# Differential attention's steps spread over two more projection units, and four reorderings around it

## The chip, the cores and the metric

The kernel runs on one core of a Trainium2 chip. The metric is the device time of one execution in microseconds. The kernel before took 1341.87 us (median of 3 runs, 1341.06 to 1343.11). One further execution was recorded by the hardware profiler; all rows below come from that one.

## The reference, cut to what matters

Two layers. In each, 128 context tokens and 512 latent tokens (five tiles of 128, tile 0 being the context) are normalised, modulated by a conditioning vector, and projected by one wide matrix into the inputs of four mixers (A gated convolution, B grouped attention, C retention, D differential attention). Each mixer's output is gated, projected back and merged:

```python
shift, scale, gate = adaln_params(c, w_ada[l], b_ada[l])
h = rms_norm(xs, norm_gain[l]) * (1.0 + scale[:, None]) + shift[:, None]
z = h @ p["w_in"]
# D: dk, dq, dv are columns of z
p = jax.nn.softmax(s, axis=-1)
a = (p[:, :, 0] - lam * p[:, :, 1]).astype(v.dtype)
o_d = jnp.einsum("bhqs,bshe->bqhe", a, v)
merged = sum(gates_i * (y_i @ p["w_branch"][i]))
xs = xs + gate[:, None] * (merged @ p["w_out"])
```

## The kernel before, in words

Every large product is made of three passes in fp32r: both operands are split into a high part (rounded by ScalarE) and a low part (the remainder, subtracted by VectorE), and TensorE adds high by high, low by high and high by low. A *unit* is one output tile of such a product, three passes of eight matmuls (L1691 for 256 columns, L1689 for two chunks of 256, L1693 for feature-major tiles).

The order of all work is one list, made by `make_plan`. Each engine walks this list and does its own part of every step, so that the list order is the order on every engine's in-order queue, and semaphores join the engines. The weights come in chunks of 256 columns (1 MB) through two raw slots `w_raw`; ScalarE rounds a chunk in four or five pieces (step `split`, L1041), VectorE makes the low parts (step `lowpart`, L1287). A load for a slot is issued by SyncE as soon as the low parts of the chunk that was in it are done.

The first stretch (up to about 41 us): the conditioning weights `w_ada` are multiplied, transposed back (step `adat`, L1745) and reduced to scale and shift; the first token tile is modulated in four quarters (step `hquarter`: ScalarE L1060 and its rounding L1068, VectorE L1352 and the low part L1358); then the key projection of D begins with tile 0, `ztok` with destination `dk` (L1691). The later token tiles are turned, modulated and rounded one after the other (`hturn`), with key and query units between.

The steps of D's attention (`query_groups`) are 48 groups: for every tile and head a score product into the bank S (step `map`, L1800), its maximum on VectorE (L1485, L1488), its exponentials on ScalarE (L1183), the combination of the two softmaxes, transposes of the probabilities through the bank TP (step `pt`, L1809), the product with the values, and transposes of the result (`oturn`, `yturn`). Queries reach TP by step `turn` (L1780) and are taken out by ScalarE (L1166). `spread` interleaves those groups with a list of main work, so that each group follows an equal share of the main work's columns (`columns` counts them). Before, the main work for D is `units(p2) + p3` (the value projection, three feature projections and the gates of branch A), and `p4`, the 16-step projection of B's keys, values and queries, follows without D beside it; `ysplits("D")` come behind its first pass.

The conditioning of the rest (the gates of layer 0 and all of layer 1) is not done on TensorE: loads of `w_ada` (step `asplit`) go through the same two raw slots, hosted by chosen weight chunks; for each, VectorE makes eight multiply-adds into `ada_sum` (step `adav`, L1312 and L1314) and TensorE turns the sum (`adas`). A condition `host` in `make_plan` chooses the chunks; sixteen loads are placed in order, twelve of them in layer 0.

POOL loads the cached keys and values of D (L886, L887) in front of its part of the statistics of tile 2 in layer 0.

The rule that places a side group, which the prediction uses:

```python
total = sum(columns(x) for m in main for x in m)
while at < len(side) and ends[at] * total <= done * ends[-1]:
    out += side[at]
    at += 1
```

Of the kernel before, what the change touches and what calls it, by code (L numbers as in the profile page):

```python
# [24 lines left out]
NT = 5  # L25
# [11 lines left out]
CONV_END = ((5, 0, 0), (11, 0, 1), (11, 1, 0), (13, 1, 1))  # L37
A_SPLIT = (17, 22)
KEY_ROOM = 1.3
B_FROM = 12  # L40
M0_AT = 228
M1_AT = 0
RET_FROM = 31
# [7 lines left out]
A_BG, A_CG, A_IN, A_GATE = 0, 256, 512, 768  # L51
B_Q, B_KV, B_GATE = 1024, 1280, 1536
C_Q, C_K, C_V, C_GATE = 1792, 2048, 2304, 2560
D_Q, D_K, D_V, D_GATE = 2816, 3072, 3328, 3584


# [59 lines left out]
def query_groups(l, br):  # L116

    rows = []
    g = 0
    parts = 2 if br == "D" else 1  # L120
    for t in range(NT):
        for h in range(4):
            if br == "D" and h % 2 == 0:
                rows.append((g, 6, [Step("cat", l=l, br=br, what="q", t=t, part=h // 2)]))
                rows.append((g + 1, 0, [Step("turn", l=l, br=br, what="q", t=t, part=h // 2)]))
            if br == "B" and h == 0:
                turned = Step("turn", l=l, br=br, what="q", t=t, part=0)
                rows.append((g + 1, 0, [turned]))
                rows.append((g + 1, 9 + (t > 0), [Step("qlow", l=l, br=br, t=t, of=turned)]))
            if br == "D" and t > 0:  # L130
                rows.append((g + 2, 9, [Step("map", l=l, br=br, t=t, h=h, comps=[0])]))
                rows.append((g + 3, 9, [Step("map", l=l, br=br, t=t, h=h, comps=[1])]))
                e = g + 3
                g += 2
            else:
                rows.append((g + 2, 9, [Step("map", l=l, br=br, t=t, h=h, comps=list(range(parts)))]))
                e = g + 2
                g += 1
            rows.append((e + 1, 10, [Step("comb", l=l, br=br, t=t, h=h)]))
            e += 2 if br == "B" or t == 0 else 3  # L140
            rows.append((e, 2, [Step("pt", l=l, br=br, t=t, h=h)]))
            if h == 3 and (br == "B" or t == 0):
                rows.append((e + 1, 1, [Step("pv", l=l, br=br, t=t, h=h, comps=[0, 1])]))
            elif h % 2 and br == "D" and t > 0:
                rows.append((e + 1, 1, [Step("pv", l=l, br=br, t=t, h=h, comps=[h // 2])]))
            if h == 3 and br == "D":
                rows.append((e + 2, 3, [Step("oturn", l=l, br=br, t=t)]))
                rows.append((e + 3, 11, [Step("onorm", l=l, br=br, t=t, part=0)]))
                rows.append((e + 5, 11, [Step("onorm", l=l, br=br, t=t, part=1)]))
                rows.append((e + 7, 3, [Step("yturn", l=l, br=br, t=t)]))  # L150
    return staged(rows)
# [25 lines left out]
def make_plan():  # L177
# [13 lines left out]
    for l in range(DEPTH):  # L191
# [3 lines left out]
        def ysplits(br):  # L195
            return [Step("ysplit", l=l, br=br, half=h) for h in range(2)]
# [85 lines left out]
        body = []  # L282

        flat = lambda groups: [s for g in groups for s in g]
        if l == 0:
# [14 lines left out]
            first = pieces(p1[0][0])  # L300
            for piece in first:
                piece.k = 1
            body += [p1[0][0]] + [Step("xfirst", l=0, t=2)] + quarter(2) + first[:2] + quarter(3) + first[2:]
            second = Step("hturn", l=0, t=1, part=1)
            body += [Step("lowpart", of=piece) for piece in first[:2]] + [second] + [Step("lowpart", of=piece) for piece in first[2:]]
            body += [Step("hround", l=0, t=1, of=second), Step("hstat", l=0, t=2), Step("xscale", l=0, t=2)]
# [32 lines left out]
            m[bg + at] = m[bg + at] + [Step("convend", l=l, b=b, half=h)]  # L339
        for at, part in zip(A_SPLIT, ysplits("A")):  # L340
            m[bg + at] = m[bg + at] + [part]
        body += spread(m, query_groups(l, "D"))

        p4[0] = p4[0] + ysplits("D")
        for t in range(NT + 1):
            body += flat(p4[3 * t:3 * t + 3])
            body += [Step("vec", l=l, br="B", t=i, part=p) for i, p in (((t - 2, 1), (t - 1, 0)) if t < NT - 1 else ((2, 1), (3, 0)) if t == NT else ()) if i >= 0]
        m = units(p4b) + p5
        m[0] = [("chunk", p4b[0][0], 1, 1)] + m[0][1:]
        for i, t, part in ((0, NT - 2, 1), (1, NT - 1, 0), (5, NT - 1, 1)):  # L350
            m[i] = m[i] + [Step("vec", l=l, br="B", t=t, part=part)]
        keys = key_groups(l, "B")
        body += flat(m[:B_FROM]) + spread(m[B_FROM:], keys + query_groups(l, "B"), lambda g: KEY_ROOM if g < len(keys) else 1)

        u = p6 + units(p6b)
        u[0] = u[0] + ysplits("B")
        body += flat(u[:RET_FROM])
        body += spread(u[RET_FROM:] + p7, retention_groups(l))

        u = p8  # L360
        u[0] = ysplits("C") + [Step("gate_out", l=l)] + u[0]
        for t in range(NT):
            u[14 + 40 * t] = u[14 + 40 * t] + [Step("xload", l=l, t=t)]
        for c in range(2):
            u[200 + 22 * c] = u[200 + 22 * c] + [Step("gate_in", l=l, c=c)]
        u[M0_AT] = u[M0_AT] + [Step("msplit", l=l, t=0)]
        body += flat(u)
        u = p9
        outs = [u[3 * i + 2][0] for i in range(2 * NT + 2)]
        for i, s in enumerate(outs):  # L370
# [33 lines left out]
    for e in plan:  # L404
        if isinstance(e, tuple):
            _, c, delay, gap, *now = e

            host = (c.src == "w_in" and c.col in (C_K, C_V, C_GATE)) or c.branch == 1 or \
                (c.branch == 2 and c.col % DM) or (c.branch == 3 and c.col % DM == 3 * CW) or \
                (c.src == "w_out" and c.col == CW)  # L410
            if later and host:
# [241 lines left out]
def build(nc, t_in, t_out, x_mid, gate_rows):  # L653
    plan = make_plan()
    ctx = ExitStack()
    with ctx:
# [219 lines left out]
        def _(pool):  # L876
# [3 lines left out]
            for s in plan:  # L880
                if s.kind == "hstat":
                    if s.t == (0 if s.l else 2):

                        if s.l > 0:
                            pool.wait_ge(to_done, s.before["to"])
                        pool.dma_start(kc[:, :], t_in["cache_diff_k"][0, s.l].rearrange("t h c d -> t (h c d)")).then_inc(cache_in, 16)  # L886
                        pool.dma_start(zv[:, NT, :], t_in["cache_diff_v"][0, s.l].rearrange("t h d -> t (h d)")).then_inc(cache_in, 16)  # L887
                if s.kind == "ztok" and s.t == 0:
# [332 lines left out]
        def _(dve):  # L1221
# [32 lines left out]
            for s in plan:  # L1254
# [92 lines left out]
                elif k == "hquarter":  # L1347
                    j = s.part
                    if j == 0:
                        dve.wait_ge(tp_done, 1)  # L1350
                    dve.wait_ge(mod_done, j + 1)
                    V.tensor_scalar(hf[0][:, (2 * j + 1) * P:(2 * j + 2) * P], TP[:, (j + 4) * P:(j + 5) * P], gs[:, 2 * j + 1, 0:1],  # L1352
                                    mod[:, 0, 2 * j + 1, 0:1], ALU.mult, ALU.add).then_inc(h_half if j == 3 else hq_dve, 1)
                    if j == 3:
                        dve.wait_ge(hh_done, 1)
                    else:
                        dve.wait_ge(hq_hi, j + 1)
# [1 line left out]
                                          h_hi[:, 2 * j:2 * j + 2, 0:P].bitcast(F32), ALU.subtract)  # L1359
                    ins.then_inc(hl_done if j == 3 else dve_step, 1)  # L1360
                    steps[0] += j < 3
                elif k == "hturn" and (s.l, s.t) != (0, 0):
                    dve.wait_ge(tp_done, s.tp + 1)
                    dve.wait_ge(mod_done, s.l + 4)
                    done = s.l * NT + s.t
# [265 lines left out]
        def _(pe):  # L1631
# [17 lines left out]
            for s in plan:  # L1649
                k = s.kind  # L1650
                if k in ("pass", "ztok", "zfeat", "gate", "out"):
# [4 lines left out]
                        k = "main"  # L1656
                    if i == 0 and seg[0] == 0 and s.bank_free:
                        pe.wait_ge(big_evac if s.bank_free[0] == "act" else out_evac, s.bank_free[1])
                    if s.kind == "ztok" and s.dest in ("dk", "dq"):
                        pe.wait_ge(hl_done if i else hh_done, NT * s.l + s.t + 1)  # L1660
                    elif s.kind == "out":
                        pe.wait_ge(ml_done if i else mh_done, NT * s.l + s.t + 1)
                    else:
                        pe.wait_ge(hl_done, NT * (s.l + 1))
# [10 lines left out]
                    else:  # L1675
                        toks = slice(P, TOK) if s.kind == "gate" else slice(s.half * HALF, (s.half + 1) * HALF)
                        c = slice(s.blk * P, (s.blk + 1) * P)
                        order = [(w_hi, h_hi), (w_hi, h_lo), (w_lo, h_hi)]
                    a, b = order[i]
                    if i == 2 and s.piece0 is None:  # L1680
                        pe.wait_ge(lo_done, s.pieces)
                    elif i == 2 and seg[0] == 0:
                        pe.wait_ge(lo_done, s.piece0 + 1)
                    for kt in range(*seg):
                        first, last = i == 0 and kt == 0, i == 2 and kt == KT - 1
# [242 lines left out]
```

## Time and profile before

| | |
|---|---|
| median of 3 runs | 1341.87 us (1341.06 to 1343.11) |
| the profiled execution | 1340.36 us, its span 1338.6 us, 1.8 us outside the span |
| TensorE matmul busy | 1309.8 us, 98% of the span |
| VectorE, ScalarE, POOL busy | 876.9, 555.3, 79.6 us |
| mean granted TensorE clock | 0.997 |

The profile page gives busy times by engine, the span in slices, the chain of work that ended last, and groups of instructions by line. The trace can be asked for the waits of one engine, for instructions in order of time (the timeline), and for busy times in a stretch. In the timeline a bracket holds the idle time of the engine just before an instruction and what released it. Matmul ends are modelled; consecutive matmuls overlap in it.

### The profile page before, as it was taken

The numbers are of one execution on the slowest core, as the hardware profiler recorded it, in microseconds if no ns is written. First come the engines' busy times: TensorE is split into PE (matmuls) and PEld (weight loads), VectorE is DVE, ScalarE is ACT, GpSimd is POOL, SyncE is SP. The second block draws the span as 40 slices with busy tenths as digits, with TensorE's granted clock in tenths as the row PEclk, the third lists the DMA queues.
The fourth block names the chain that finished last, engine by engine and source line by source line (L and its number), as shares of the span: only waits on it lengthen the run. The fifth ranks groups of instructions, "written<-read, shape, count | busy, mean of one in ns | idle before, by whom it ended". The sixth has DMA issues, their size and how long they took to land.

```text
span 1338.6 us, 23459 instructions
## 1 busy us (share of the span) xinstructions
PE 1309.8 (98%) x7901; PEld 1129.9 (84%) x7901; DVE 876.9 (66%) x1741; ACT 555.3 (41%) x1208; POOL 79.6 (6%) x99
## 2 busy tenths in 40 slices
PE   5999999999999999999999999999999999999997
PEld 2899988888888987888889999888988899778886
DVE  3686776457774588866875667754766756764355
ACT  1675665334553322223354565542455423222241
POOL 1000000010000001100010000001100000011000
PEclk9999999999999999999999999999999999999999
DMA  9422221123023333364442212122221153214322
GB/s 344 163 65 70 76 78 34 55 79 97 32 64 99 107 111 103 113 203 150 155 148 64 68 42 78 40 64 79 79 72 33 36 165 115 79 40 127 126 79 79
DMA packets 102389, 127.61 MB, mean 95 GB/s; under 512 B 4140, under 2 KB 84744, under 8 KB 102280
## 3 DMA queue, kind: packets, MB, share of 16 engines
q1 hardware_dynamic: 98088, 112.47, 26.0%
q0 software_dynamic: 4192, 13.65, 3.4%
q8 instruction: 73, 1.20, 0.4%
q14 instruction: 36, 0.29, 0.1%
HBM read 119.80 MB, written 6.31 MB: 94 GB/s over the span
## 4 chain that ended last, share of the span: by engine, by line
PE 94%; DVE 2%; issue 1%; ACT 1%; DMA 1%; SPq 0%; POOL 0%; DVEq 0%; ACTq 0%; POOLq 0%
PE G L1693 40%; PE G L1689 21%; PE G L1691 9%; PE BK L1715 7%; PE TO L1823 3%; PE TP L1809 3%; PE S L1800 2%; PE BK L1713 2%; PE TP L1780 1%; PE S L1802 1%; PE S L1803 1%; PE BK L1737 1%; DMA early_raw<-in_w_ada 1%; PE TO L1842 1%; PE TP L1768 1%
## 5 line engine op out<-in xcount | busy, mean ns | idle before, releaser
L1287 DVE TENSOR_TENSOR w_lo<-w_raw,w_hi 128x512 fp32r<-128x512 f32 x312 | 207.4, 687 | 78.2 <-ACT w_hi L1041 77.4
L1693 PE MATMUL G<-h_hi,w_hi 128*128 128x512 f32 (+1 forms) x960 | 210.4, 356 | 0.0
L1693 PE MATMUL G<-h_hi,w_lo 128*128 128x512 f32 (+1 forms) x960 | 209.6, 355 | 0.0
L1693 PE MATMUL G<-h_lo,w_hi 128*128 128x512 f32 (+1 forms) x960 | 206.9, 354 | 0.0
L1041 ACT ACTIVATE w_hi<-w_raw 128x512 fp32r<-128x512 f32 x312 | 182.6, 623 | 45.1 <-DMA w_raw<-in_w_branch 19.9
L1693 PEld LDWEIGHTS G<-h_lo,w_hi 128*128 128x128 f32 x960 | 162.5, 188 | 18.8
L1693 PEld LDWEIGHTS G<-h_hi,w_lo 128*128 128x128 f32 x960 | 162.1, 188 | 18.3
L1693 PEld LDWEIGHTS G<-h_hi,w_hi 128*128 128x128 f32 x960 | 161.0, 188 | 17.8 <-issue 0.3
L1183 ACT ACTIVATE work<-S,neg_max 128x640 f32<-128x640 f32 (+1 forms) x120 | 85.2, 710 | 119.8 <-DVE neg_max L1488 108.5
L1689 PE MATMUL G<-w_hi,h_lo 128*128 128x512 f32 x416 | 105.8, 392 | 0.0
L1689 PE MATMUL G<-w_hi,h_hi 128*128 128x512 f32 x416 | 104.8, 392 | 0.1
L1689 PE MATMUL G<-w_lo,h_hi 128*128 128x512 f32 x416 | 104.6, 390 | 0.0
L1488 DVE TENSOR_REDUCE neg_max<-S 128x1 f32<-128x640 f32 x96 | 78.7, 820 | 19.6 <-PE S L1803 13.7
L1689 PEld LDWEIGHTS G<-w_lo,h_hi 128*128 128x128 f32 x416 | 77.7, 188 | 16.2 <-issue 0.3
L1689 PEld LDWEIGHTS G<-w_hi,h_lo 128*128 128x128 f32 x416 | 77.2, 188 | 16.0 <-DVE h_lo L1605 0.3
L1689 PEld LDWEIGHTS G<-w_hi,h_hi 128*128 128x128 f32 x416 | 76.6, 188 | 15.9 <-ACT w_hi L1041 0.6
L1314 DVE SCALAR_TENSOR_TENSOR ada_sum<-w_raw,cond_w,ada_sum 128x512 f32<-128x512 f32 x112 | 79.0, 747 | 7.6 <-DMA w_raw<-in_w_ada 5.5
L1190 ACT ACTIVATE work<-TP 128x640 f32<-128x640 f32 (+1 forms) x80 | 49.6, 620 | 59.1 <-PE TP L1809 58.5
L1136 ACT ACTIVATE work<-G 128x512 f32<-128x512 f32 x40 | 23.8, 596 | 100.2 <-PE G L1693 65.7
L1136 ACT ACTIVATE tg<-G 128x512 f32<-128x512 f32 x40 | 23.8, 595 | 89.4 <-PE G L1693 62.7
L1691 PE MATMUL G<-w_hi,h_hi 128*128 128x256 f32 x384 | 55.7, 287 | 2.8 <-ACT h_hi L1068 2.5
L1691 PE MATMUL G<-w_hi,h_lo 128*128 128x256 f32 x384 | 55.2, 287 | 0.1
(268 smaller groups left out, 1838.6 us busy)
## 6 DMA issues: line engine op xcount, KB each, us to landing
w_raw<-in_w_mgate SPq DMA_DIRECT2D x32, 1024.0 KB, 5.4
w_raw<-in_w_in SPq DMA_DIRECT2D x29, 1024.0 KB, 5.4
w_raw<-in_w_ada SPq DMA_DIRECT2D x17, 1024.0 KB, 5.2
w_raw<-in_w_branch SPq DMA_DIRECT2D x32, 256.0 KB, 5.8
w_raw<-in_w_out SPq DMA_DIRECT2D x8, 1024.0 KB, 5.1
early_raw<-in_w_ada SPq DMA_DIRECT2D x6, 1024.0 KB, 10.8
work<-gate_rows POOLq DMA_DIRECT2D x4, 512.0 KB, 4.1
za<-in_x_prompt POOLq DMA_DIRECT2D x2, 512.0 KB, 8.8
```

Of the source, the lines that this page charges most:

```text
L1041: nc.scalar.activation(w_hi[:, s.n % 2, a:b, :], raw_rows(s), ACT.Copy).then_inc(hi_done, 1)
L1136: nc.scalar.activation(tgs[s.tg % 2], g[:, :], ACT.Tanh, scale=0.5).then_inc(big_evac, 1)
L1183: nc.scalar.activation(dst, src, ACT.Exp, bias=neg_max[:, col:col + 1], accum_out=e_sum[:, col:col + 1]).then_inc(exp_done, 1)
L1190: nc.scalar.activation(p_slot(s), TP[:, 0:n], ACT.Copy).then_inc(tp_evac, 1)
L1287: V.tensor_tensor(w_lo[:, s.n % 2, a:b, :], raw_rows(s), w_hi[:, s.n % 2, a:b, :].bitcast(F32), ALU.subtract).then_inc(lo_done, 1)
L1314: V.scalar_tensor_tensor(out=ada_sum[:, c, :], in0=row, scalar=w, in1=ada_sum[:, c, :], op0=ALU.mult, op1=ALU.add).then_inc(ada_added, 1)
L1488: V.tensor_reduce(neg_max[:, col:col + 1], S[:, :].rearrange("p (a n) -> p a n", a=2)[:, :, 0:HALF], AX.XY, ALU.max, negate=True).then_inc ...
L1689: ins = mm(g[:, :].rearrange("p (c n) -> p c n", c=2), a[:, kt, t], b[:, 0:2, kt, :], start=first, stop=last)
L1691: ins = mm(g[:, 0:CW], a[:, kt, t], b[:, w, kt, :], start=first, stop=last)
L1693: ins = mm(g[:, 0:toks.stop - toks.start], a[:, w, kt, c], b[:, kt, toks], start=first, stop=last)
L1715: ins = mm(BK[:, :], a[:, w, KT + kt, c], b[:, kt, P:TOK], start=first, stop=last)
L1809: ins = nc.tensor.transpose(TP[:, i * P:(i + 1) * P], e_slot(s.e_at[0])[:, i * P:(i + 1) * P], ident)
```

## The change

1. `spread` for D now gets `m + p4[:D_OVER]` with `D_OVER = 6`: two more units (six entries) of the projection behind it. `ysplits("D")` move to the seventh entry of `p4`. The vector steps of B inside `p4` keep their places.
2. In the groups of D, the query turn of tile 1, heads 0 and 1, moves within its group from the front to behind the score product.
3. In the first stretch of layer 0, the first two `split` pieces move in front of the third quarter, and the VectorE low parts of quarters 2 and 3 become a step of their own (`hqlow`) behind the quarters.
4. POOL's loads of D's cached keys and values in layer 0 wait for the last piece of the first weight chunk.
5. The key projection of D in layer 0, tiles 2 to 4, adds its three products in the order high by high, high by low weight, low by high.
6. The hosts of the conditioning loads: the last gate chunk of branch A and the chunk `B_KV` are added, the first two gate chunks of branch B are dropped.

`B_OVER` and `C_OVER` are 0 and `X_AT` is 14, so that those lines do what they did.

```diff
-                rows.append((g + 1, 0, [Step("turn", l=l, br=br, what="q", t=t, part=h // 2)]))
+                rows.append((g + 1, 9.5 if t == 1 and h == 0 else 0, [Step("turn", l=l, br=br, what="q", t=t, part=h // 2)]))
...
-            body += [p1[0][0]] + [Step("xfirst", l=0, t=2)] + quarter(2) + first[:2] + quarter(3) + first[2:]
+            body += [p1[0][0]] + [Step("xfirst", l=0, t=2)] + first[:2] + quarter(2) + quarter(3) + first[2:]
+            body += [Step("hqlow", l=0, part=j) for j in (2, 3)]
...
-        body += spread(m, query_groups(l, "D"))
-
-        p4[0] = p4[0] + ysplits("D")
...
+        body += spread(m + p4[:D_OVER], query_groups(l, "D"))
+        p4[D_OVER] = p4[D_OVER] + ysplits("D")
+        body += flat(p4[D_OVER:])
...
-            host = (c.src == "w_in" and c.col in (C_K, C_V, C_GATE)) or c.branch == 1 or \
+            rest = chunks[chunks.index(c):]
+            ahead = [x.branch for x in rest[1:3]]
+            host = (c.src == "w_in" and c.col in HOSTS) or (c.branch == 0 and ahead[0] is None) or (c.branch == 1 and 2 in ahead) or \
...
                         if s.l > 0:
                             pool.wait_ge(to_done, s.before["to"])
+                        else:
+                            pool.wait_ge(first_in[3], 16)
...
+                if k == "hquarter" and s.part < 2 or k == "hqlow":
+                    j = s.part
...
+                    low_last = s.kind == "ztok" and s.dest == "dk" and s.l == 0 and s.t >= 2
+                    term = (0, 2, 1)[i] if low_last else i
                     if s.kind == "ztok" and s.dest in ("dk", "dq"):
-                        pe.wait_ge(hl_done if i else hh_done, NT * s.l + s.t + 1)
+                        pe.wait_ge(hl_done if term == 1 or i == 2 else hh_done, NT * s.l + s.t + 1)
```

## Rows read from the trace of the kernel before

**Rows 1.** The page: busy us and share of the span, by engine.

```profile
PE 1309.8 (98%) x7901; PEld 1129.9 (84%) x7901; DVE 876.9 (66%) x1741; ACT 555.3 (41%) x1208; POOL 79.6 (6%) x99
```

**Rows 2.** Waits of PE: line, releaser, us in total, times, longest.

```profile
PE S L1800 <- ACT work L1183: 1.8, 4, 0.6
PE TP L1809 <- ACT q_stack L1166: 1.4, 2, 0.7
PE TO L1830 <- DVE gy L1549: 0.9, 1, 0.9
```

**Rows 3.** Busy by stretch: length, PE, PEld, DVE, ACT, POOL, clock, DMA, GB/s.

```profile
37.00:40.40 3.40, 3.40 (x16) 3.40 (x17) 3.40 (x8) 2.80 (x6) 0.00 (x0) 0.50 1.05 377
```

**Rows 4.** Timeline of ACT, DVE, PE: start us, length us, instruction, idle before.

```profile
33.79 1.13 ACT L1041 ACTIVATE w_hi<-w_raw 128x512 fp32r<-128x512 f32 x2
35.41 0.42 ACT L1068 ACTIVATE h_hi<-merged 128x256 fp32r<-128x256 f32 x1
...
34.26 0.17 DVE L1299 TENSOR_REDUCE mod<-TO 128x4 f32<-128x16 f32 x1
...
32.98 0.38 PE L1745 MATMUL TO<-cst,tg 128*128 128x128 f32 x2
35.88 1.82 PE L1691 MATMUL G<-w_hi,h_hi 128*128 128x256 f32 x8 [2.51 <-ACT h_hi L1068]
```

**Rows 5.** Timeline of PE: key unit of tile 2, then a query unit.

```profile
47.61 1.19 PE L1691 MATMUL G<-w_hi,h_hi 128*128 128x256 f32 x8
48.82 1.21 PE L1691 MATMUL G<-w_hi,h_lo 128*128 128x256 f32 x8
...
58.85 1.19 PE L1691 MATMUL G<-w_hi,h_hi 128*128 128x256 f32 x8
59.88 1.12 PE L1691 MATMUL G<-w_hi,h_lo 128*128 128x256 f32 x8
```

**Rows 6.** Timeline of PE and ACT around the query turn of tile 1, layer 0.

```profile
120.88 0.60 PE L1780 MATMUL TP<-cst,work 128*128 128x128 f32 x4
122.17 0.33 PE L1809 MATMUL TP<-cst,work 128*128 128x128 f32 x1 [0.69 <-ACT q_stack L1166]
122.52 0.66 PE L1693 MATMUL G<-h_hi,w_lo 128*128 128x320 f32 x3
...
122.54 0.28 ACT L1190 ACTIVATE work<-TP 128x128 f32<-128x128 f32 x1 [0.42 <-PE TP L1809]
```

**Rows 7.** Timeline of PE: second score product of tile 0, layers 0 and 1.

```profile
114.06 0.44 PE L1800 MATMUL S<-k_stack,q_stack 128*128 128x128 f32 x2 [0.27 <-ACT work L1183]
...
762.96 0.44 PE L1800 MATMUL S<-k_stack,q_stack 128*128 128x128 f32 x2 [0.50 <-ACT work L1183]
```

**Rows 8.** Timeline of DVE and PE: a score product of tile 3, layer 0.

```profile
184.31 0.82 DVE L1432 TENSOR_TENSOR y_lo<-merged,y_hi 128x640 fp32r<-128x640 f32 x1
185.05 0.82 DVE L1488 TENSOR_REDUCE neg_max<-S 128x1 f32<-128x640 f32 x1
...
186.84 0.56 PE L1800 MATMUL S<-k_stack,q_stack 128*128 128x320 f32 x2 [0.56 <-ACT work L1183]
```

**Rows 9.** Timeline of DVE and PE in the retention of layer 0.

```profile
528.07 1.41 DVE L1314 SCALAR_TENSOR_TENSOR ada_sum<-w_raw,cond_w,ada_sum 128x512 f32<-128x512 f32 x2
...
530.47 0.44 PE L1830 MATMUL TO<-cst,rb 128*128 128x128 f32 x2 [0.91 <-DVE gy L1549]
```

**Rows 10.** Weight loads of 240 to 300 us (line, landing), the second unit, and its stretch.

```profile
L849 SPq DMA_DIRECT2D w_raw<-in_w_in x2: 368/368/368, 244.8 to 263.9; - x2
DMA to landing us min/median/max: 5.3/5.4/5.5
...
271.68 2.00 PE L1689 MATMUL G<-w_hi,h_hi 128*128 128x512 f32 x8
...
269.00:283.00 14.00, 14.00 (x74) 12.07 (x74) 7.16 (x14) 4.59 (x13) 3.51 (x5) 1.00 0.33 108
```

**Rows 11.** Timeline of PE and POOL: last conditioning product, first statistic behind the cache loads.

```profile
30.17 1.07 PE L1737 MATMUL BK<-early_raw,cond_w 128*32 128x512 f32 x8
...
41.33 0.56 POOL L918 TENSOR_TENSOR rs<-st,small 128x1 f32<-128x1 f32 x1 [23.29 <-DVE st L1338]
```

More of the change, by code:

```diff
@@ L39 @@
 KEY_ROOM = 1.3
+D_OVER = 6
+B_OVER = 0
+C_OVER = 0
+X_AT = 14
 B_FROM = 12
@@ L53 @@
 C_Q, C_K, C_V, C_GATE = 1792, 2048, 2304, 2560
+HOSTS = (B_KV, C_K, C_V, C_GATE)
 D_Q, D_K, D_V, D_GATE = 2816, 3072, 3328, 3584
@@ L341, in make_plan @@
             m[bg + at] = m[bg + at] + [part]
-        body += spread(m, query_groups(l, "D"))
-        p4[0] = p4[0] + ysplits("D")
         for t in range(NT + 1):
-            body += flat(p4[3 * t:3 * t + 3])
-            body += [Step("vec", l=l, br="B", t=i, part=p) for i, p in (((t - 2, 1), (t - 1, 0)) if t < NT - 1 else ((2, 1), (3, 0)) if t == NT else ()) if i >= 0]
+            for i, p in ((t - 2, 1), (t - 1, 0)) if t < NT - 1 else ((2, 1), (3, 0)) if t == NT else ():
+                if i >= 0:
+                    p4[3 * t + 2] = p4[3 * t + 2] + [Step("vec", l=l, br="B", t=i, part=p)]
+        body += spread(m + p4[:D_OVER], query_groups(l, "D"))
+        p4[D_OVER] = p4[D_OVER] + ysplits("D")
+        body += flat(p4[D_OVER:])
         m = units(p4b) + p5
@@ L352, in make_plan @@
         keys = key_groups(l, "B")
-        body += flat(m[:B_FROM]) + spread(m[B_FROM:], keys + query_groups(l, "B"), lambda g: KEY_ROOM if g < len(keys) else 1)
+        body += flat(m[:B_FROM]) + spread(m[B_FROM:] + p6[:B_OVER], keys + query_groups(l, "B"), lambda g: KEY_ROOM if g < len(keys) else 1)
         u = p6 + units(p6b)
-        u[0] = u[0] + ysplits("B")
-        body += flat(u[:RET_FROM])
-        body += spread(u[RET_FROM:] + p7, retention_groups(l))
+        u[B_OVER] = u[B_OVER] + ysplits("B")
+        body += flat(u[B_OVER:RET_FROM])
+        body += spread(u[RET_FROM:] + p7 + p8[:C_OVER], retention_groups(l))
         u = p8
-        u[0] = ysplits("C") + [Step("gate_out", l=l)] + u[0]
+        u[C_OVER] = ysplits("C") + [Step("gate_out", l=l)] + u[C_OVER]
         for t in range(NT):
-            u[14 + 40 * t] = u[14 + 40 * t] + [Step("xload", l=l, t=t)]
+            u[X_AT + 40 * t] = u[X_AT + 40 * t] + [Step("xload", l=l, t=t)]
         for c in range(2):
@@ L366, in make_plan @@
         u[M0_AT] = u[M0_AT] + [Step("msplit", l=l, t=0)]
-        body += flat(u)
+        body += flat(u[C_OVER:])
         u = p9
@@ L1361, in _ @@
                     steps[0] += j < 3
-                elif k == "hturn" and (s.l, s.t) != (0, 0):
+                if k == "hturn" and (s.l, s.t) != (0, 0):
                     dve.wait_ge(tp_done, s.tp + 1)
@@ L1678, in _ @@
                         order = [(w_hi, h_hi), (w_hi, h_lo), (w_lo, h_hi)]
-                    a, b = order[i]
-                    if i == 2 and s.piece0 is None:
+                    a, b = order[term]
+                    if term == 2 and s.piece0 is None:
                         pe.wait_ge(lo_done, s.pieces)
-                    elif i == 2 and seg[0] == 0:
+                    elif term == 2 and seg[0] == 0:
                         pe.wait_ge(lo_done, s.piece0 + 1)
```

## The prediction

> **What bounds the kernel now.** I read the page first: TensorE is busy for 98% of the span, the other engines for at most 66% [rows 1]. So no other engine can give much: what is left is time in which TensorE waits, and stretches at a low clock. I therefore took the list of TensorE's waits, and for each of them the timeline around it. Apart from the loading before 33 us the list holds one wait of 2.51 us before the first projection [rows 4], four waits of the score products for ScalarE, 1.8 us together, two of the probability transposes, 1.4 us, and one of 0.9 us in the retention [rows 2]. The reader should see that each is below 3 us, that their sum is under 7 us, and that the change touches the places of all of them. One more correction: in the timeline consecutive passes overlap, as modelled ends lie past the next start. A pass of 1.19 us is followed 1.03 us later by the next [rows 5]. A wait after such an end is thus about 0.16 us longer than its bracket says.
>
> **The change part by part.**
>
> *First roundings.* Before the first key unit ScalarE has to round quarter 3 of the tile. Two weight roundings of 1.13 us stand between quarter 2 and quarter 3 on ScalarE, and on VectorE the low part of quarter 2 stands in front of the reduction of quarter 3's modulation, which starts at 34.26, though TensorE's transposes for it ended at 32.98 + 0.38 = 33.36 [rows 4]. The change takes both out of the way: the weight roundings go before quarter 2, where ScalarE waits for modulation anyway, and the reduction can start at about 33.4. So quarter 3 comes 34.26 - 33.39 = 0.87 us earlier, and the first unit starts at 35.0 in place of 35.88. The weight pieces 2 and 3 and their low parts follow in the same order, and move with it. Term: 0.87. The lower end is 0.5, if the first unit then meets the low clock for longer, the upper 0.87 plus what the clock gives back (a rival below).
>
> *Low by high last.* In the key unit of tile 2 the second pass starts 1.21 us after the first, since it waits for the low part of the tile; in a unit that waits for nothing it is 1.03 [rows 5]. With the order changed the low part is wanted one pass later, when it is there. Three tiles have it: 3 x 0.18 = 0.54. The wait for the high part stays.
>
> *Query turn of tile 1.* The turn is followed at once by a probability transpose into the same bank, which waits 0.69 us until ScalarE has taken the queries out; from the turn to the next projection pass it takes 122.52 - 120.88 = 1.64 us [rows 6]. Behind the change the transpose and the score product come first, and the turn waits for ScalarE's copy of 0.28 us. The copy ended 122.82 - 122.17 = 0.65 us after the transpose began [rows 6], so the turn starts at about 0.70 and is done for the next pass after its 0.60 less the overlap of 0.16, about 1.14 in all: a gain of 0.5 in each layer, 1.0. The bounds are 0 (a weight rounding of 0.6 us in ScalarE's queue just ahead) and 2 x 0.85 (the copy is hidden).
>
> *D's steps on more main work.* By the counting rule the main work of D has 15 entries of 2304 columns, 36 of 2816 and ten gate units of 16320, in sum 299136, for 48 groups: 6232 a group. The two units add 6912 + 13056, so a group gets 6648, 6.7% more. Two effects follow. Groups 2 and 3 (score products of tile 0, heads 0 and 1) have two passes between them now, and the second product waits 0.27 us in layer 0 and 0.50 in layer 1 [rows 7]; after the change three passes lie between, and a pass (about 1.0 us) is longer than either wait. Term: 0.43 + 0.66 = 1.09 with the correction above. Next: the other two waits of that kind, 0.56 [rows 8] and its twin in layer 1 (by the total in rows 2 also some 0.53). There the maximum stands behind a low part of 0.82 us of branch A [rows 8]. The groups move against branch A's steps, and the score products get 0.2 us more room, so I take half of 0.72 + 0.69, that is 0.70; the bounds are 0 and 1.41. On the other side, products that now go without a wait can meet such a low part. All waits of this kind cost 1.8 us before [rows 2]; I take a third, 0.6, as the price of new ones, with bounds 0 and 1.8. The last groups, which now lie in the two added units, hold a normalisation and two transposes. Nothing waits for them: the split of D's result moves with them, and its readers are the gates some 35 us later.
>
> *Conditioning loads.* In the retention of layer 0 a transpose waits 0.91 us for VectorE, where two conditioning multiply-adds, 1.41 us, stand ahead of what it needs [rows 9]. Two of the four loads around it move to the end of branch A's gates and to B's first projection. Term: 0.91 + 0.16 = 1.07. In layer 1 four hosts move in the same way, but no wait of TensorE stands there: 0. What is paid: sixteen multiply-adds of 0.74 us, 12 us of VectorE, come into the projection of B, where VectorE is busy for 7.16 of 14 us [rows 10], and the raw slots rotate. Loads take the slots in turn, so the query chunk of B now has to wait for the slot of the chunk just before it. Its load leaves at 263.9 in place of 244.8, lands after 5.4 us at 269.3, and its first piece is rounded 0.6 us later, at 269.9; the second unit wants it at 271.68 [rows 10]. The cover is 1.8 us, so I cost it at nothing; the third rival is the case where it is gone.
>
> *Cache loads.* They are 2 x 128 KB, and at 377 GB/s [rows 3] take 0.7 us of the stream that brings the conditioning weights. TensorE starts the last conditioning product at 30.17 [rows 11], straight behind warming products that end at the same time; an earlier landing finds it busy. Term: 0, upper bound 0.7. On POOL the next work behind the new wait comes 23 us later than the loads do now, at 41.33 [rows 11], when the first weight chunk, all of which the unit begun at 35.88 uses, has long landed: nothing is held up. The Trainium skill (DMA: Bandwidth & Descriptors, Issuing engines are not separate DMA queues) says that transfers of all issuing engines run on the same 16 DMA engines and interleave. By that rule POOL's loads do delay SyncE's, and the sum would be 0.7 us larger if the last product waited on its landing; the trace does not settle it, as warming products and landing end together.
>
> **Sum.** 0.87 + 0.54 + 1.0 + 1.09 + 0.70 + 1.07 - 0.6 = 4.67 us, from 1340.36 of the profiled execution to 1335.7. That execution lies 1.5 us below the median of 1341.87; against the median it is 1337.2.
>
> **The rivals.**
>
> *The clock stays up as well.* TensorE's clock is granted at half, 1.2 GHz, from 37.0 to 40.4, right after the 2.5 us wait [rows 3, 4]. At 2.4 GHz the work of these 3.4 us takes 1.7. The wait becomes 1.6 us, so the fall may not come. Not all of 1.7 can be had, as the third pass then waits for VectorE's low parts; half, 0.85, is my value. If also the other half of the score waits goes (0.7) and no new ones come (0.6), the time is 1337.2 - 2.15 = 1335.0, with the cache loads' 0.7 at 1334.3. For it: the shorter wait; against it: the wait is still longer than any behind 41 us. The Trainium skill (TensorE: Matmul & The Clock Gate, Part 1) says that the throttled state is the default and activity releases it; the trace agrees, 0.50 behind the wait.
>
> *The waits come back elsewhere.* Score products wait as much as now at new places (the terms 1.09 and 0.70 are lost) and the turn waits as the transpose did (1.0 lost), with no price besides (0.6 returned): 1337.2 + 2.2 = 1339.4, and up to 1340.3 if the first unit gains nothing either. For it: ScalarE and VectorE do as much work in the same stretch. Against it: group 3's cover is a whole pass.
>
> *B's query chunk lands late.* This is the case that ends slower. If the low parts of the chunk before it are late by more than the 1.8 us of cover, the second unit of B's projection waits, in both layers, for all of the rest. To lose 4.67 and 2.7 more, the wait must be 3.7 us a layer, so that the slot comes free 5.5 us later than at 263.9. At 5 us a layer, one landing, the time is 1337.2 + 2 x 5 = 1347.2. For it: 12 us more VectorE work nearby; against it: VectorE has half its time free there.
>
> **How the numbers follow.** My forecast, 1337.2, has a chance of 0.53, its own range 1335.5 to 1339; the clock rival 0.18; waits that come back 0.22; the late chunk 0.07. The range is 1334.2 to 1340.6: it takes in the first three but for their edges. A measurement of this kernel can tell some 0.2%, 2.7 us, from no change, so faster means below 1339.2. The forecast and the clock rival lie there, and a small part of the third: 0.73. Same: 0.20. Slower: 0.07.
>
> **What would show it.** In the changed profile the first key unit should start near 35.0 and the bracket there fall to 1.6; the second passes of the key units should follow their first at 1.03; the bracket of 0.69 at the transposes should be gone and one of about 0.3 stand at the turn; the score products' waits should fall from four to two; the 0.91 in the retention should be gone. The forecast is wrong if a wait for a weight rounding appears at the second unit of B's projection, or if the score products of tiles 2 to 4 show more than 2 us of waits.

## The result, and the profile after

The changed kernel takes 1333.35 us (median of 4 runs, 1331.39 to 1333.91) beside 1341.84 us for the kernel before on the same chip: a ratio of 0.9933, 95% interval [0.9918, 0.9949]. It is 8.5 us faster (6.8 to 11.0 by the interval); I had forecast 4.7, and the time lies below the low end of my range. The direction was right, the size was not.

The profiled execution took 1331.39 us, the fastest of the four, with a span of 1329.6 us where the kernel before had 1338.6. Line numbers moved: L1691 is now L1706, L1737 is L1752, L1800 is L1815, L1809 is L1824, L1830 is L1845, L1183 is L1194.

First the page (engine, busy us, share, instructions), which answers [rows 1]:

```profile
PE 1304.0 (98%) x7901; PEld 1127.9 (85%) x7901; DVE 877.5 (66%) x1741; ACT 556.9 (42%) x1208; POOL 79.3 (6%) x99
```

The instructions of each engine are as many as before, and PE is busy for 5.8 us less: part of what went was never shown as idle time. Next the waits of PE after the change (line, releaser: us in total, times, longest), which answer [rows 2]:

```profile
PE BK L1752 <- DMA early_raw<-in_w_ada: 3.4, 3, 2.1
...
PE G L1706 <- ACT h_hi L1079: 1.7, 1, 1.7
PE G L1706 <- DVE w_lo L1298: 0.6, 1, 0.6
...
PE TP L1795 <- ACT work L1201: 0.2, 1, 0.2
```

All three rows of [rows 2] are gone, and 0.2 us stands at the query turn (L1795). Now the view that I had not read: the waits of PEld, the row in which the trace shows TensorE's weight loads. First the kernel before, then the changed one.

```profile
PEld S L1800 <- ACT work L1183: 4.3, 12, 0.8
...
PEld TP L1809 <- ACT q_stack L1166: 1.9, 2, 0.9
...
PEld G L1691 <- DVE h_lo L1378: 0.7, 3, 0.2
```

```profile
PEld S L1815 <- ACT work L1194: 0.6, 2, 0.3
```

The score products waited 12 times and 4.3 us for ScalarE's probabilities, not 4 times and 1.8 us. One of the eight that the matmul row hides, in the timelines of PE and then of PEld before the change (start us, length us, instruction, idle before it in brackets):

```profile
152.70 0.38 PE L1836 MATMUL TO<-cst,o_s 128*128 128x128 f32 x2
153.11 0.56 PE L1800 MATMUL S<-k_stack,q_stack 128*128 128x320 f32 x2
```

```profile
152.59 0.25 PEld L1836 LDWEIGHTS TO<-cst,o_s 128*128 128x128 f32 x2
153.11 0.30 PEld L1800 LDWEIGHTS S<-k_stack,q_stack 128*128 128x128 f32 x2 [0.27 <-ACT work L1183]
```

In PE's timeline the product starts 0.03 us after the modelled end of the transposes (152.70 + 0.38), and there is no bracket. The weight load, which in the trace carries the semaphore's wait, stood for 0.27 us.

The leads below tell where the time went: the start of the same projection pass in the kernel before, less its start in the changed kernel, both from the timeline. I call the time from the first pass beside D's attention steps (110 us) to the pass at 303 us, in the projection of B, D's stretch.

```
first key unit of D, layer 0                    1.96 us
first pass of D's stretch, layer 0              2.84
first pass behind the query turn                3.80
projection of B (303 us)                        4.35
retention, start and end                  4.33, 6.05
layer 1: D's stretch, behind the query turn     6.02, 7.25
layer 1: projection of B                        7.81
layer 1: retention, start and end         8.03, 8.94
```

Eight transposes of conditioning sums in each layer, 0.86 us, only moved from the retention to the projection of B. With that put back, D's stretch gives 4.35 - 2.84 + 0.86 = 2.37 us in layer 0 and 2.65 in layer 1, 5.0 of the 9.0. For these, my turn and widening together came to 2.19.

The first stretch after the change (timeline of PE), which answers [rows 4, 5, 11]:

```profile
29.07 1.07 PE L1752 MATMUL BK<-early_raw,cond_w 128*32 128x512 f32 x8 [0.65 <-DMA early_raw<-in_w_ada]
...
33.92 1.54 PE L1706 MATMUL G<-w_hi,h_hi 128*128 128x256 f32 x8 [1.66 <-ACT h_hi L1079]
...
37.46 1.11 PE L1706 MATMUL G<-w_lo,h_hi 128*128 128x256 f32 x4 [0.57 <-DVE w_lo L1298]
...
45.65 1.19 PE L1706 MATMUL G<-w_hi,h_hi 128*128 128x256 f32 x8 [0.46 <-issue]
46.67 1.12 PE L1706 MATMUL G<-w_lo,h_hi 128*128 128x256 f32 x8
47.63 1.12 PE L1706 MATMUL G<-w_hi,h_lo 128*128 128x256 f32 x8
48.59 1.04 PE L1783 MATMUL TP<-cst,work 128*128 128x128 f32 x8
```

From the last conditioning product to the first key unit it is 33.92 - 29.07 = 4.85 us, where it was 35.88 - 30.17 = 5.71: 0.86 gained. The product itself starts 1.10 earlier; no other profile starts it so early (experiments 8 and 9). The key unit of tile 2 takes 48.59 - 45.65 = 2.94 us, its passes 1.02 and 0.96 apart.

### The profile page after: what moved, and what is told of

It reads as the page before. It is cut to its first block, busy times and chain, and to the rows that moved or that the text cites. A ratio compares the mean times of both kernels' runs of the same rounds, so it can differ in the third digit from the quotient of the medians.

```text
span 1329.6 us, 23454 instructions
## 1 busy us (share of the span) xinstructions
PE 1304.0 (98%) x7901; PEld 1127.9 (85%) x7901; DVE 877.5 (66%) x1741; ACT 556.9 (42%) x1208; POOL 79.3 (6%) x99
## 4 chain that ended last, share of the span: by engine, by line
PE 96%; DMA 1%; DVE 1%; issue 1%; ACT 0%; SPq 0%; POOL 0%; DVEq 0%; ACTq 0%; POOLq 0%
PE G L1708 41%; PE G L1704 21%; PE G L1706 10%; PE BK L1730 7%; PE TO L1838 3%; PE TP L1824 3%; PE S L1815 2%; PE BK L1728 2%; DMA early_raw<-in_w_ada 1%; PE TP L1795 1%; PE S L1817 1%; PE S L1818 1%; PE TO L1857 1%; PE S L1771 1%; PE TP L1783 1%
## 5 line engine op out<-in xcount | busy, mean ns | idle before, releaser
L1194 ACT ACTIVATE work<-S,neg_max 128x640 f32<-128x640 f32 (+1 forms) x120 | 85.2, 710 | 125.1 <-DVE neg_max L1501 113.0
L1706 PE MATMUL G<-w_hi,h_hi 128*128 128x256 f32 x384 | 55.4, 286 | 2.2 <-ACT h_hi L1079 1.7
L1706 PE MATMUL G<-w_lo,h_hi 128*128 128x256 f32 x384 | 54.8, 284 | 0.7 <-DVE w_lo L1298 0.6
```

The costliest lines, as they stand in the source:

```text
L1194: nc.scalar.activation(dst, src, ACT.Exp, bias=neg_max[:, col:col + 1], accum_out=e_sum[:, col:col + 1]).then_inc(exp_done, 1)
L1706: ins = mm(g[:, 0:CW], a[:, kt, t], b[:, w, kt, :], start=first, stop=last)
```

## The experiments

The kernel before, measured along with them, has medians of 1341.65 to 1342.05 us. "Lead" is as in the table above. The medians of experiments 6, 7, 8, 10 and 11 lie 0.6 to 1.6 us above the changed kernel's, and their intervals overlap with its; for these parts the leads, each from one profile, carry the argument.

**1. The changed kernel without the widening.**

```diff
-D_OVER = 6
+D_OVER = 0
```

> The changed kernel with D_OVER = 0: D's 48 groups share the main work as before, the rest of the change stays. Theory (the wider groups themselves removed all four waits of the score products and more): the waits of 0.27 and 0.56 us in layer 0 and 0.50 and 0.53 in layer 1 return, and D's stretch gets about 1.9 us longer in each layer; time about 1333.4 + 3.8 = 1337.2. Rival (they went because the turn moved and the conditioning loads left): no more than one of the four returns, time below 1334.6.

Measured: 1337.82 us, ratio 0.9968 [0.9955, 0.9981], so 4.5 above the changed kernel. Between the start of D's stretch and the projection of B the lead falls by 0.26 us in layer 0, where the changed kernel gains 1.51: the widening is worth 1.77 there, and 2.12 in layer 1, 3.89 in all. The waits of PEld are those of the kernel before:

```profile
PEld S L1815 <- ACT work L1194: 4.3, 12, 0.8
```

4.3 less the 0.6 left after the change is 3.7, close to 3.89. PE's row shows 1.8 here, as in [rows 2], less than half.

**2. The kernel before with the widening alone.**

```diff
-        body += spread(m, query_groups(l, "D"))
...
+        body += spread(m + p4[:D_OVER], query_groups(l, "D"))
+        p4[D_OVER] = p4[D_OVER] + ysplits("D")
+        body += flat(p4[D_OVER:])
```

> The kernel before with the widening alone: branch D's attention steps also reach over the two units that follow its gates. Theory (the widening is worth what the weight-load row says): the 12 waits of the score products' weight loads for the probabilities of ScalarE, 4.3 us in the kernel before, go to at most 1 us, the time falls by 3.5 to 4.1 us, to about 1338, and the two 0.7 us brackets of the query turn stay. Rival (only the matmul row's four waits go, my term of 1.8 less 0.6): the time falls by about 1.2 us, to 1340.6. Second rival (the widening needs the turn's move to pay): between them, with waits for the probabilities left near the turn.

Measured: 1338.11 us, ratio 0.9971 [0.9959, 0.9983], 3.7 below the kernel before. D's stretch gains 1.91 us in layer 0 and 2.16 in layer 1. PEld's wait is down to 0.6, and the waits of the query turn are all there:

```profile
PEld TP L1811 <- ACT q_stack L1168: 1.9, 2, 0.9
...
PEld S L1802 <- ACT work L1185: 0.6, 2, 0.3
```

So the widening needs no other part of the change, and its size is that of PEld's wait in the kernel before. My own sizing, the first rival here, fell.

**3. Half as much of the widening.**

```diff
-D_OVER = 6
+D_OVER = 3
```

> The changed kernel with the widening over one unit of three passes less than the whole two units: D's groups get 6376 columns of main work in place of 6648 (6232 before). Theory (room: the wait falls in proportion to the columns a group gets): a third of the extra room is there, so a third to a half of the 3.9 us stays gained: weight-load waits for the probabilities of 2 to 3 us, time 1335.3 to 1336. Rival (place: it decides alone where the groups' steps fall against branch A's rounding steps): the waits are either near 4 us or below 1 us, and the time is 1337 or 1333.4.

Measured: 1336.78 us, ratio 0.9961 [0.9946, 0.9976], between the theory's 1336 and the rival's 1337. Against experiment 1, D's stretch gains 0.59 us in layer 0 and 0.57 in layer 1: 30% of the 3.89 for a third of the columns. But the waits are not the old ones made shorter. PEld's wait for the probabilities is down to 1.5, below the theory's 2 to 3, and others are new, here one at a transpose in PE's list:

```profile
PEld S L1815 <- ACT work L1194: 1.5, 4, 0.5
```

```profile
PE TP L1824 <- DVE work L1516: 0.6, 2, 0.3
```

Room alone does not describe this, and the sum of the waits is neither of the two that the rival named; place has a part in it.

**4. More of the widening.** In this order a statistic of B falls between the two halves of D's last normalisation and overwrites its roots, so that D's last tile is scaled with the roots of B; no work is left out.

```diff
-D_OVER = 6
+D_OVER = 9
```

> The changed kernel with the widening three passes further into the next unit: D's groups get 6920 columns of main work in place of 6648 (6232 before). Theory (room: what a group gets decides): the weight loads' waits for the probabilities, 0.6 us in the changed kernel, stay below 1 us, and the time is within 0.6 us of the changed kernel's 1333.4, as there is little left to win. Rival (place: where each group's steps fall against branch A's roundings decides, so that another shift brings other waits): brackets of 0.3 to 0.8 us return in the score products or transposes, 2 us or more in sum, and the time is 1335 or more.

Measured: 1339.03 us, ratio 0.9977 [0.9968, 0.9986], 5.7 above the changed kernel. With 272 columns more for each group D's stretch is 0.60 us longer than without any widening. The score products wait hardly more than in the changed kernel, as the theory had it:

```profile
PEld S L1815 <- ACT work L1194: 0.7, 2, 0.4
```

The time is lost at other steps, which is nearer to the rival. PE's waits, and the turn in the timelines of PE and ACT:

```profile
PE S L1771 <- DVE ada_sum L1325: 1.8, 2, 0.9
...
PE TP L1795 <- ACT work L1201: 1.5, 2, 0.8
```

```profile
122.33 0.66 PE L1795 MATMUL TP<-cst,work 128*128 128x128 f32 x4 [0.77 <-ACT work L1201]
```

```profile
120.82 0.62 ACT L1052 ACTIVATE w_hi<-w_raw 128x512 fp32r<-128x512 f32 x1
121.34 0.44 ACT L1142 ACTIVATE gy<-G 128x320 f32<-128x320 f32 x1
121.67 0.43 ACT L1143 ACTIVATE tg<-G 128x320 f32<-128x320 f32 x1
121.99 0.28 ACT L1201 ACTIVATE work<-TP 128x128 f32<-128x128 f32 x1
```

The groups have moved against ScalarE's other work: a weight rounding of 0.62 us and two evictions now stand ahead of the copy for which the turn waits. A conditioning sum is also wanted 0.9 us before it is complete, once a layer. With the overlap of 0.16 that is 2.2 us, half of the 4.5 by which D's stretch falls behind the changed kernel's. The old hosts turn no conditioning sum in B's projection, so this half hangs on change 6 as well as on the widening.

**5. The kernel before with branch A's splits later.**

```diff
-A_SPLIT = (17, 22)
+A_SPLIT = (22, 28)
```

> The kernel before with one change: branch A's two splits of its result, whose low parts of 0.82 us stand ahead of the maximum on VectorE near 184 and 832 us, come five and six units later in D's stretch. Theory (these low parts make the third score wait, as my prediction had it): the waits of 0.5 to 0.8 us there go, and unless they come back at the new place the time falls by 1.3 to 1.5 us, to 1340.5. Rival (the group itself is too short there, whatever stands ahead): the waits stay and the time stays at 1341.9. Second rival: the waits move along to the group that now meets the low parts: the time stays, with the waits about 20 us later.

Measured: 1346.81 us, ratio 1.0032 [1.0023, 1.0042], slower, which none of the three expected. The wait near 187 us of [rows 8] is gone, and its twin in layer 1, and PEld's waits for the probabilities fall from 4.3 us to

```profile
PEld S L1800 <- ACT work L1183: 2.3, 7, 0.7
```

The splits come five and six entries of the main work later, not units as I wrote. Timeline of DVE, then of ACT:

```profile
184.82 0.82 DVE L1488 TENSOR_REDUCE neg_max<-S 128x1 f32<-128x640 f32 x1
```

```profile
186.36 0.19 ACT L1183 ACTIVATION_READ_ACCUMULATOR work<-S,neg_max 128x1 f32 x1
```

This execution runs 0.61 us late here, so the maximum, at 185.05 before, comes 185.05 + 0.61 - 184.82 = 0.84 us earlier: the length of one low part. The exponentials end at 186.55. The score product could have started at about 186.6, an estimate from the passes before it in both timelines, so its wait goes whether or not TensorE is held up elsewhere. The step that the experiment tests holds.

But the branch's product now waits for its split. Timeline of PE, then busy time by stretch (length, PE, PEld, DVE, ACT, POOL, clock, DMA, GB/s):

```profile
184.67 1.52 PE L1693 MATMUL G<-h_hi,w_lo 128*128 128x512 f32 x6
188.14 0.70 PE L1715 MATMUL BK<-y_hi,w_hi 128*128 128x512 f32 x2 [1.95 <-issue]
```

```profile
186.00:189.10 3.10, 1.16 (x7) 0.86 (x7) 2.32 (x4) 2.18 (x5) 0.00 (x0) 1.00 0.00 0
189.10:192.50 3.40, 3.40 (x10) 2.72 (x9) 2.50 (x4) 1.40 (x3) 0.00 (x0) 0.50 0.00 0
192.50:196.00 3.50, 3.50 (x20) 2.93 (x20) 0.92 (x2) 1.01 (x2) 0.00 (x0) 1.00 0.00 0
```

The wait is 1.95 + 0.16 = 2.11 us, and right behind it the granted clock stands at half for 3.4 us. D's stretch is 2.92 us longer in layer 0: 2.11 of new wait, less the 0.79 by which PEld waited there before (the longest of its list above), leaves 1.60 for the clock. In layer 1, where the clock falls in the same way, it is 3.08 from behind the query turn; 2.24 - 0.77 of that are waits, which leaves 1.61.

**6. The query turn back at the front.**

```diff
-                rows.append((g + 1, 9.5 if t == 1 and h == 0 else 0, [Step("turn", l=l, br=br, what="q", t=t, part=h // 2)]))
+                rows.append((g + 1, 0, [Step("turn", l=l, br=br, what="q", t=t, part=h // 2)]))
```

> The changed kernel with the query turn of tile 1 back at the front of its group. Theory: the probability transpose behind it waits about 0.7 us again in each layer, the wait of 0.2 at the turn goes; the net is 0.45 a layer, time 1333.4 + 0.9 = 1334.3. Rival (with wider groups the move is worth nothing): no bracket at the transpose, time unchanged within 0.3.

Measured: 1334.91 us, ratio 0.9948 [0.9933, 0.9963]. The two waits of [rows 2] are back, and D's stretch loses 0.45 us in layer 0 and 0.48 in layer 1 of the changed kernel's gain. The turn is worth 0.93; I had 1.0.

**7. The old hosts of the conditioning loads.**

```diff
-            host = (c.src == "w_in" and c.col in HOSTS) or (c.branch == 0 and ahead[0] is None) or (c.branch == 1 and 2 in ahead) or \
+            host = (c.src == "w_in" and c.col in (C_K, C_V, C_GATE)) or c.branch == 1 or \
```

> The changed kernel with the conditioning loads at their old hosts. Theory: the wait of 0.9 us for VectorE in the retention of layer 0 returns, four transposes of a sum lie again in each layer's retention and leave the projection of B, which nets to nothing; time 1333.4 + 0.8 to 1.1 = 1334.4. Rival (the loads cost something at their new place, as the raw slots rotate and VectorE has 12 us more there): the stretch of B's projection gets shorter by over 0.5 us a layer besides the transposes, time 1333.4 or less.

Measured: 1334.87 us, ratio 0.9945 [0.993, 0.996]. The wait in the retention is back:

```profile
PE TO L1845 <- DVE gy L1562: 0.9, 1, 0.9
```

From behind the query turn to the end of the retention the changed kernel gains 0.74 us more in layer 0 and 0.10 more in layer 1: 0.84 in all, where I had 1.07. The gain depends on the execution. With the new hosts a product of the retention, at 477 us in the changed kernel, waits for VectorE; by the leads that takes 0.31 us there and 0.25 to 1.26 in the seven other profiles with these hosts, and nothing in the five with the old ones. The longest is that of experiment 8, here in PE's list, without the overlap:

```profile
PE TO L1855 <- DVE work L1565: 1.0, 1, 1.0
```

At 0.75, the mean of the eight, the part would be worth 0.84 + 0.31 - 0.75 = 0.4.

**8 and 9. The cached loads without their wait, and the kernel before with that wait alone.** The edit is that of experiment 8; experiment 9 adds the same two lines.

```diff
-                        else:
-                            pool.wait_ge(first_in[3], 16)
```

> The changed kernel without POOL's wait before D's cached keys and values. Theory A (the loads take 0.7 us of the weight stream and the last conditioning product waits for its landing): the product starts at 30.0 or later in place of 29.07, time 1333.4 + 0.8 = 1334.2. Theory B (the product was early since the clock rose to full at 14.3 us and not at 19.9, which differs between executions): with an early rise the product starts at 30.0, bound by the landing, with a late one at 30.2, bound by the work before it; the time then differs by less than the spread of the runs, about 0.3.

> The kernel before with one change: the cached keys' and values' loads wait for the quarter of the first input. Theory (the landing is not what the last conditioning product waits for unless the clock rises early): that product starts where the clock's rise puts it, near 30.2 with a rise at 20, and the first key unit starts 5.7 us later as before; span 1338.3 to 1338.8. Rival (the loads delayed the weights): it starts 0.7 us earlier at the same rise, and the span is 0.7 us shorter.

Measured: 1333.98 us, ratio 0.9938 [0.9921, 0.9954], for the first, and one run of 1341.66 for the second. The start of the last conditioning product follows the rise of the clock, with the wait or without: the clock rises to its full level at 21.7 and 20.4 us, and the product starts at 30.79 and 30.38. In experiment 1, with the wait and a rise at 20.0, it starts at 30.03; in the kernel before, without the wait and with a rise at 19.9, at 30.17. So the wait is worth 0.1 to 0.2 us at most at such a rise.

The loads do delay the weights, though. From the landing of the fifth chunk of conditioning weights to that of the last it takes 8.9 us in the four profiles without the wait, and 8.1 to 8.2 in the nine with it. At the early rise of the changed kernel's profile the last product waits for that landing (0.65 in its bracket). Landed 0.7 us later, it would have started 0.7 later by this estimate; so of the 1.10 us some 0.7 need both the early rise and the wait. No profile has an early rise without the wait.

**10. The first roundings in the old order.**

```diff
-            body += [p1[0][0]] + [Step("xfirst", l=0, t=2)] + first[:2] + quarter(2) + quarter(3) + first[2:]
-            body += [Step("hqlow", l=0, part=j) for j in (2, 3)]
+            body += [p1[0][0]] + [Step("xfirst", l=0, t=2)] + quarter(2) + first[:2] + quarter(3) + first[2:]
```

> The changed kernel with the first roundings in the old order. Theory (the order gains 0.87 us, and the clock's half level behind the first key unit comes with the longer wait): the first key unit starts 5.7 us behind the last conditioning product in place of 4.85, with a bracket of about 2.5 us, and the time is 0.9 us above the changed kernel's, 1334.2; with a half level of some 3 us behind the wait it is 1.7 us more, 1335.9. Rival (the order gains nothing, the start follows the clock's rise alone): the distance stays at 4.85 and the time at 1333.4.

Measured: 1334.59 us, ratio 0.9946 [0.9931, 0.9961], 1.2 above the changed kernel. The first key unit starts 5.71 us behind the last conditioning product, as before, and the half clock is back:

```profile
38.10:40.40 2.30, 2.30 (x14) 2.30 (x12) 2.30 (x6) 1.70 (x5) 0.00 (x0) 0.50 1.07 346
40.40:41.50 1.10, 1.10 (x6) 1.03 (x6) 1.10 (x2) 1.10 (x4) 0.00 (x0) 0.51 1.15 295
```

Yet the stretch behind the first key unit gains 0.84 us on the kernel before, as much as the 0.87 of the changed kernel, which has no half clock there:

```profile
38.10:40.40 2.30, 2.30 (x19) 2.30 (x20) 1.62 (x3) 2.30 (x6) 0.56 (x1) 1.00 1.05 347
```

**11. The low parts multiplied in the old order.**

```diff
-                    low_last = s.kind == "ztok" and s.dest == "dk" and s.l == 0 and s.t >= 2
+                    low_last = False
```

> The changed kernel with the weights' low parts multiplied in the old place, not last. Theory: the second pass of the key units of tiles 2 and 3 of the first stretch starts 1.2 us behind the first in place of 1.03, 0.2 us for each, and the time is 0.4 to 0.7 us above the changed kernel's, 1333.8 to 1334.1. Rival (the low parts are there by then, since the roundings come earlier): 1.03 stays and the time is the same, 1333.4.

Measured: 1334.77 us, ratio 0.9946 [0.9929, 0.9962], 1.4 above the changed kernel; this profile has 1.10 us of the wait in the retention (experiment 7), 0.8 more than the changed kernel's. What the change puts last is the low part of the token tile, `h_lo`, for tiles 2 to 4, not the weights' as I wrote. The stretch behind the first key unit gains nothing on the kernel before, though no half clock stands in it:

```profile
38.10:40.40 2.30, 1.62 (x11) 1.22 (x10) 2.30 (x5) 1.72 (x2) 0.00 (x0) 1.00 1.07 352
```

PE is busy for 1.62 of 2.30 us here, and VectorE for all of it.

## Why the prediction came out wrong

**The step that failed is the term of the wider groups.** I put it at 1.09 + 0.70 - 0.6 = 1.2 us, and it measures 3.9. I took the waits from PE's row alone: four waits, 1.8 us [rows 2]. The weight loads of the same products carry 12 waits and 4.3 us, and with the widening 0.6 are left. My correction for overlapping ends could only lengthen a bracket that is there; eight waits had none. By PEld's timeline the four waits that I knew are 2.8 us and the eight hidden ones 1.5. The other two parts of the term failed as well: half of the two later waits was to stay (none stayed), and a third of 1.8 was to come back as new waits (0.6 is left on PEld's row, which 3.7 already counts). The hidden waits are 1.5 us of what I missed, these two guesses 1.3. The Trainium skill (Perfetto Trace Analysis, Identifying the Most-Contended Engine) warns that the busy share of the matmul row is a poor measure of how close a kernel is to its limit, and would have MFU, the share of the peak rate that the useful work reaches, and the weight loads' busy share read instead. This case's matmul row misled in another way, by 1.8 us of waits for 4.3; the weight loads' busy share went from 84% to 85% only, and it was the list of that row's waits that had the answer.

**What was behind the waits.** The low parts of branch A stood ahead of the maximum, as I had said: with them moved, the maximum came 0.84 us earlier and the waits near 187 and 835 us went (experiment 5). That more columns shorten such waits in proportion fell with experiments 3 and 4. Six entries of widening are worth 3.9 us, three are worth 1.2, nine cost 0.6. The score products' own waits do fall with the columns and then stay: 4.3, 1.5, 0.6 and 0.7 us with none, three, six and nine entries. What differs is the waits that come at other steps, where a step lands behind ScalarE's or VectorE's other work. Which share of the 3.9 is room and which is place is not settled.

**First roundings: right.** 0.87 was forecast, 0.86 measured, and experiment 10 gives it back.

**Low by high last: mis-sized.** I had 0.54 from the second pass of each key unit, 1.21 - 1.03. The third pass was late as well: in the kernel before it follows at 49.87 - 48.82 = 1.05, and now at 0.96. The timeline of the kernel before goes on behind [rows 5]:

```profile
49.87 1.12 PE L1691 MATMUL G<-w_lo,h_hi 128*128 128x256 f32 x8
50.83 1.04 PE L1768 MATMUL TP<-cst,work 128*128 128x128 f32 x8
```

50.83 - 47.61 = 3.22 us, against 2.94 after: 0.28 for each of three tiles, 0.84; experiment 11 shows 0.87. The whole unit was the thing to measure.

**Query turn: right**, 0.93 for 1.0; the wait of some 0.3 that I expected at the turn is 0.2. **Conditioning loads: right in kind**, 0.84 for 1.07: the wait of 0.91 went, but a new one took part of it back, which I had put at nothing. It is short in this profile; that the part came so near is luck (0.4 with the mean of eight profiles). The query chunk of B showed no wait, so the third rival did not come about. **Cache loads: right at a late rise of the clock**, 0.1 to 0.2 at most; at the one early rise some 0.7, my upper bound. I had left open whether they delay the weights: the landings show that they do, by 0.7 to 0.8 us.

**The sum.** 0.86 + 0.84 + 0.93 + 3.89 + 0.84 = 7.4 us, where I had 4.67; 2.7 of the difference of 2.7 is the wider groups' (0.3 more at the low parts, 0.3 less at the turn and the loads). The profiled pair differs by 9.0: 1.10 more is its early start, some 0.7 of it with the help of the held-back cache loads, and 0.2 stands in layer 1 just ahead of the retention, with or without the widening (experiments 1 and 2 have it too). That 0.2 and the rest, 0.3, I can't trace to a part of the change. The medians differ by 8.5, and their interval does not tell that from 7.4.

**The clock rival: the event was right, the price wrong.** No half clock stands in the first stretch of the changed kernel, nor in any of the seven others whose first key unit waits 1.7 us. With the 2.5 us wait it stands in four of five executions (the kernel before and experiments 2, 9 and 10, but not 5). I priced it at 0.85; it is worth nothing there. Experiments 2 and 5 run the same program in that stretch, one with the fall and one without, and from the first key unit to D's stretch both differ from the kernel before by no more than 0.04 us. Without the fall TensorE waits for the weights' low parts, as the 0.57 at 37.46 us shows. The Trainium skill (TensorE: Matmul & The Clock Gate, Terms) puts the penalty at the throttled time times the share of pulses withheld. For 3.4 us at half that is, as an estimate, 1.7. The runs agree in the middle of D's stretch, 1.6 in experiment 5, and not in the first stretch, where VectorE is busy all the time that the clock is low [rows 3].

## What to carry to other kernels

Read the waits of the weight loads as well as those of the matmuls, and measure a unit from its start to the start of what follows it, since the end of a matmul in the trace is modelled and can cover a wait. Spreading attention steps over more main work did not pay in proportion to the columns here, as new waits came where steps landed behind other engines' work; so try sizes on either side. A dip of the clock was worth something only where TensorE set the pace.

## What was unexpected of the hardware

TensorE's clock rises to its full level at another moment in each execution: 14.3 us in the profiled run of the changed kernel, 19.9 to 23.1 us in the twelve other profiles. The start of the last conditioning product follows it, from 29.07 us to 31.44. At 14.3 it no longer waits for the clock but for a landing, by 0.65 us. So of the gap between the two first profiles 1.1 us hangs on the moment of the rise, some 0.7 of it together with the held-back cache loads: a pair of single profiles can differ by more than most parts of this change are worth.

Behind waits of 2.1 and 2.2 us in the middle of dense work the clock fell to half, in both layers of experiment 5, at a cost of 1.6 us each: three quarters of what the wait itself cost.
